# Output projection of the retention by output group, two buffers joined from halves, down weights in column halves

### What is the reference?

```python
for l in range(DEPTH):                       # DEPTH = 2
    shift, scale, gate = adaln(c, ada_mix_w[l], ada_mix_b[l])
    h = modulate(x, shift, scale)
    y = ab_mixer(h, ...) if l % 2 == 0 else retention_mixer(h, ...)
    x = layer_norm(DEEPNORM_ALPHA * x + (1.0 + gate[:, None, :]) * y, ln_mix_g[l], ln_mix_b[l])
    shift, scale, gate = adaln(c, ada_ffn_w[l], ada_ffn_b[l])
    h = modulate(x, shift, scale)
    y = hier_moe(h, moe_rg_w[l], ..., moe_w_gate[l], moe_w_up[l], moe_w_down[l])
    x = layer_norm(DEEPNORM_ALPHA * x + (1.0 + gate[:, None, :]) * y, ln_ffn_g[l], ln_ffn_b[l])

def retention_mixer(h, w_in, gn_g, w_out, cos, sin):
    ...
    y = jax.nn.silu(g) * o.reshape(b, s, RET_HEADS * RET_DV)   # 256 x 2048
    return y @ w_out                                           # 2048 x 1024

def expert_step(acc, params):                # in hier_moe, 32 experts of width 256
    wg, wu, wd, cw = params
    y = (jax.nn.silu(hf @ wg) * (hf @ wu)) @ wd
    return acc + cw[:, None] * y.astype(jnp.float32), None
```

### What was edited?

- The retention's last four parts (of 16; two loads of two) are worked off group by group: all four parts for one token tile and column half, then the next, so that each bank is signalled when its own twelve matmuls are through. The twelve parts before stay part by part.
- Vector 10's column form moves ahead of those last parts on TensorE, and ahead of the residual on VectorE; vector 11's moves from the router to behind the last parts, and to behind the modulated transposes on VectorE.
- Two of the nine places (2 and 7) are put together from halves of the two large arrays W and M, and take two transfers. The order of places changes, and in the second layer chunk 3 is loaded once eight output parts are used, chunk 4 once the last head is transposed, three quarters of chunk 5 before the projection ends.
- A down chunk holds one column half for the whole inner dimension (512 columns, 256 rows of an expert), instead of half the inner dimension with all columns. A DMA row is then 512 float32 and not 1024. The inner dimension is laid out k-major, so the products before it are written without a stride.
- In the last quad the scatter and the statistics of the first column half come before the second down chunk is used.

```diff
...
-PLACE_ORDER = ((3, 4, 0, 1, 2, 5, 8, 6, 7), (3, 4, 5, 6, 0, 1, 2, 7, 8))
+PLACE_ORDER = ((3, 4, 0, 1, 7, 5, 8, 6, 2), (3, 4, 5, 7, 6, 8, 0, 1, 2))
+MIXED = (2, 7)
...
-        places = [[at[:, D * e:D * (e + 1)] for e in range(PER_QUAD)]
-                  for at in [W[:, 4096 * j:4096 * (j + 1)] for j in range(6)] + [M[:, 12288:16384], M[:, 8192:12288]]]
+        runs = {at: [W[:, 4096 * at:4096 * (at + 1)]] for at in (0, 1, 3, 4, 5)}
+        runs |= {6: [M[:, 12288:16384]], 7: [M[:, 8192:10240], W[:, 8192:10240]], 2: [W[:, 10240:12288], M[:, 10240:12288]]}
+        places = [[run[:, D * e:D * (e + 1)] for run in runs[at] for e in range(PER_QUAD // len(runs[at]))]
+                  for at in range(PLACES - 1)]
         places.append([M[:, 5120 + D * e:5120 + D * (e + 1)] for e in range(PER_QUAD - 1)] + [gates[:, 0, :]])
 
         def pieces(l, n):
 
             if l == 0 and n < PIECED:
                 return PER_QUAD
-            return 2 if PLACE_ORDER[l][n % PLACES] == SPLIT_PLACE else 1
+            return 2 if PLACE_ORDER[l][n % PLACES] in (SPLIT_PLACE,) + MIXED else 1
...
-        wd_d = a["moe_w_down"].rearrange("l e (p k) n -> (l e) p (k n)", k=KF)
+        wd_d = a["moe_w_down"].rearrange("l e (k p) n -> (l e k) p n", k=KF)
...
+            def chunk_src(l, n):
+                i, r = n // CHUNKS, n % CHUNKS
+                four = slice(EXPERTS * l + PER_QUAD * i, EXPERTS * l + PER_QUAD * (i + 1))
+                if r < 4:
+                    return (wg_d, wu_d)[r // 2][four, :, D * (r % 2):D * (r % 2 + 1)]
+                rows = slice(KF * four.start, KF * four.stop)
+                return wd_d[rows, :, HALF * (r - 4):HALF * (r - 3)]
+
+            def load_run(at, l, n, e, count):
+
+                ld, src = chunk(l, n)[1], chunk_src(l, n)
+                rows = src.shape[0] // PER_QUAD
+                sp.dma_start(at.rearrange("p (e n) -> p e n", e=rows * count),
+                             src[rows * e:rows * (e + count)].rearrange("e p n -> p e n")).then_inc(ld, 16)
+
+            def load_three(l, n):
+                load_run(M[:, 5120:8192], l, n, 0, 3)
+
+            def load_fourth(l, n):
+                load_run(gates[:, 0, :], l, n, 3, 1)
+
             def load_chunk(l, n):
 
                 if n >= PLACES:
                     sp.wait_ge(chunk_used, LAYER_CHUNKS * l + n - PLACES + 1)
-                i, r = n // CHUNKS, n % CHUNKS
-                dst, ld, _ = chunk(l, n)
-                src = (wg_d, wu_d, wd_d)[r // 2][EXPERTS * l + PER_QUAD * i:EXPERTS * l + PER_QUAD * (i + 1),
-                                                 :, D * (r % 2):D * (r % 2 + 1)]
                 at = PLACE_ORDER[l][n % PLACES]
                 if at == SPLIT_PLACE:
-                    sp.dma_start(M[:, 5120:8192].rearrange("p (e n) -> p e n", e=3), src[0:3].rearrange("e p n -> p e n"))\
-                      .then_inc(ld, 16)
-                    sp.dma_start(dst[3], src[3]).then_inc(ld, 16)
+                    load_three(l, n)
+                    load_fourth(l, n)
                     return
-                at = W[:, 4096 * at:4096 * (at + 1)] if at < 6 else (M[:, 12288:16384], M[:, 8192:12288])[at - 6]
-                sp.dma_start(at.rearrange("p (e n) -> p e n", e=PER_QUAD), src.rearrange("e p n -> p e n")).then_inc(ld, 16)
+                each = PER_QUAD // len(runs[at])
+                for j, run in enumerate(runs[at]):
+                    load_run(run, l, n, each * j, each)
...
             load_chunk(1, 2)
+            sp.wait_ge(part_used, halves_used(2 * (RET_PARTS + 3) + 1))
+            load_chunk(1, 3)
             sp.wait_ge(ryT_ps, RH)
-            load_chunk(1, 3)
+            load_chunk(1, 4)
+            sp.wait_ge(w_lo_ready, 2 * (RET_PARTS + 7) - 4)
+            load_three(1, 5)
             sp.wait_ge(y_ps, 8)
-            for n in range(4, LAYER_CHUNKS):
-                if n == SPLIT_PLACE:
-                    sp.wait_ge(third_ps, THIRDS)
+            load_chunk(1, 6)
+            sp.wait_ge(third_ps, THIRDS)
+            load_fourth(1, 5)
+            for n in range(7, LAYER_CHUNKS):
                 load_chunk(1, n)
             load_ln(3)
             dense_loads(1)
...
                 if l == 0:
                     third(6, 6)
                     third_direct(1)
-                else:
-                    third(11, 6)
...
-                for k in range(KF):
-                    w = use_chunk(l, CHUNKS * i + 4 + k)
-                    for h in range(2):
+                for h in range(2):
+                    w = use_chunk(l, CHUNKS * i + 4 + h)
+                    for k in range(KF):
                         for e in range(PER_QUAD):
                             ins = pe.matmul(PS[SLOTS * e:SLOTS * (e + 1), DOWN[h], :],
                                             turn[b][:, P * k + SLOTS * e:P * k + SLOTS * (e + 1)],
-                                            w[e][:, HALF * h:HALF * (h + 1)], start=(k == 0), stop=(k == KF - 1))
-                        if h == 0 and k == KF - 1:
-                            ins.then_inc(down_ps, 1)
+                                            w[e][:, HALF * k:HALF * (k + 1)], start=(k == 0), stop=(k == KF - 1))
                     ins.then_inc(chunk_used, 1)
+                    if i == QUADS - 1:
+                        scatter(q, b, h)
+
             def experts(l):
                 gather(QUADS * l, 0)
                 for i in range(QUADS):
                     quad(l, i)
-                for h in range(2):
-                    scatter(QUADS * (l + 1) - 1, 1, h)
                 d = dense[l]
...
-            for j in range(2 * OUT_PARTS):
+            def out_half(j, t, h):
                 q = 2 * RET_PARTS + j
-                pe.wait_ge(w_lo_ready, q - 3)
+                tok, cut = slice(SEQ * j + P * t, SEQ * j + P * (t + 1)), slice(HALF * h, HALF * (h + 1))
+                pe.matmul(PS[:, 2 * t + h, :], yT_hi[:, tok], w_hi[q % 4][:, cut], start=(j == 0), stop=False)
+                pe.matmul(PS[:, 2 * t + h, :], yT_hi[:, tok], w_lo[q % 4][:, cut], start=False, stop=False)
+                return pe.matmul(PS[:, 2 * t + h, :], yT_lo[:, tok], w_hi[q % 4][:, cut], start=False, stop=(j == RV // P - 1))
+
+            last = 2 * OUT_PARTS - 4
+            for j in range(last):
+                pe.wait_ge(w_lo_ready, 2 * RET_PARTS + j - 3)
                 pe.wait_ge(ryT_lo, j + 1)
-                tok = [slice(SEQ * j + P * t, SEQ * j + P * (t + 1)) for t in range(TT)]
                 for t in range(TT):
                     for h in range(2):
-                        cut = slice(HALF * h, HALF * (h + 1))
-                        pe.matmul(PS[:, 2 * t + h, :], yT_hi[:, tok[t]], w_hi[q % 4][:, cut], start=(j == 0), stop=False)
-                        pe.matmul(PS[:, 2 * t + h, :], yT_hi[:, tok[t]], w_lo[q % 4][:, cut], start=False, stop=False)
-                        ins = pe.matmul(PS[:, 2 * t + h, :], yT_lo[:, tok[t]], w_hi[q % 4][:, cut], start=False,
-                                        stop=(j == RV // P - 1))
-                        if j == 2 * OUT_PARTS - 1:
-                            ins.then_inc(y_ps, 1)
-                if j < 2 * OUT_PARTS - 1:
-                    ins.then_inc(part_used, 1)
+                        ins = out_half(j, t, h)
+                ins.then_inc(part_used, 1)
                 if j % 2 and j // 2 + 3 < RH:
                     turn_y(j // 2 + 3)
             pe.wait_ge(ryT_lo, RV // P)
             third(10, 4)
+            for t in range(TT):
+                for h in range(2):
+                    for j in range(last, 2 * OUT_PARTS):
+                        if t + h == 0:
+                            pe.wait_ge(w_lo_ready, 2 * RET_PARTS + j - 3)
+                        ins = out_half(j, t, h)
+                    ins.then_inc(y_ps, 1)
+            third(11, 6)
 
 
             turn_x(3)
...
-            def gate_y(l, q):
-                for h in range(2):
-                    if h:
-                        dve.wait_ge(chunk_used, CHUNKS * (q + 1))
-                    else:
-                        dve.wait_ge(down_ps, q + 1)
-                    cut = slice(HALF * h, HALF * (h + 1))
-                    dve.tensor_tensor(y_sb[:, cut], PS[:, DOWN[h], :], gates[:, 2 * l + 1, cut], ALU.mult).then_inc(y_ready, 1)
+            def gate_y(l, q, h):
+                dve.wait_ge(chunk_used, CHUNKS * q + 5 + h)
+                cut = slice(HALF * h, HALF * (h + 1))
+                dve.tensor_tensor(y_sb[:, cut], PS[:, DOWN[h], :], gates[:, 2 * l + 1, cut], ALU.mult).then_inc(y_ready, 1)
 
             def quad(l, i):
                 q = QUADS * l + i
                 b = q % 2
                 dve.wait_ge(silu_ready, q + 1)
-                dve.tensor_tensor(act_sb.rearrange("p (k f) -> p f k", k=KF), silu_sb.rearrange("p (f k) -> p f k", k=KF),
-                                  PS[:, GU, FE:2 * FE].rearrange("p (f k) -> p f k", k=KF), ALU.mult).then_inc(act_ready, 1)
```

(28 more changed lines are left out.)

### What did one profiled run look like?

One profiled execution on the slowest core, in us unless ns is written; L12 is line 12 of the kernel. 1 busy time (PEld: TensorE's weight loads), 2 busy tenths in 40 slices (PEclk: granted clock), 3 DMA queues, 4 the chain that ended last, 5 costly groups with the idle time before them and its releaser, 6 DMA issues.

```text
span 890.9 us, 11750 instructions
## 1 busy us (share of the span) xinstructions
PE 745.3 (84%) x4896; PEld 510.6 (57%) x4896; DVE 402.7 (45%) x726; ACT 207.2 (23%) x411; POOL 112.5 (13%) x52
## 2 busy tenths in 40 slices
PE   1498889899997877877988899989689999877874
PEld 1276764475665535533666688868566666545531
DVE  5957967731111001107798987985551111011005
ACT  0025341121111101102315345554122111011100
POOL 1000231020000000303297400000020000000130
PEclk9599999999999999998999999989979999999997
DMA  9989799999999999996875798767588999999994
GB/s 343 392 305 327 241 345 372 409 408 408 409 409 409 408 410 409 408 402 203 307 267 205 259 324 299 272 225 309 206 349 338 409 408 408 409 409 409 409 409 168
DMA packets 94384, 307.72 MB, mean 345 GB/s; under 512 B 10965, under 2 KB 12022, under 8 KB 94202
## 3 DMA queue, kind: packets, MB, share of 16 engines
q1 hardware_dynamic: 92016, 306.85, 89.7%
q10 hardware_dynamic: 2314, 0.10, 0.2%
HBM read 305.89 MB, written 1.05 MB: 345 GB/s over the span
## 4 chain that ended last, share of the span: by engine, by line
PE 47%; DMA 29%; DVE 10%; POOL 6%; ACT 3%; issue 3%; SPq 1%; DVEq 0%; ACTq 0%; POOLq 0%
DMA W<-in_moe_w_gate 14%; PE PS L1071 8%; PE PS L1036 8%; DMA W<-in_moe_w_down 5%; PE PS L1046 4%; PE PS L1108 3%; PE PS L1268 3%; DMA M<-in_ada_mix_w 3%; PE PS L1345 2%; PE PS L1346 2%; PE PS L1347 2%; DMA M<-in_moe_w_gate 2%; DVE M L1457 2%; DMA gates<-in_moe_w_gate 2%; PE PS L1397 2%
## 5 line engine op out<-in xcount | busy, mean ns | idle before, releaser
L1036 PEld LDWEIGHTS PS<-M,x 128*128 128x128 f32 x512 | 123.2, 335 | 8.5 <-issue 6.3
L1036 PE MATMUL PS<-M,x 128*128 128x128 f32 x512 | 126.2, 408 | 2.0 <-DVE M L1626 2.0
L1651 DVE TENSOR_TENSOR M<-M,PS 128x256 f32<-128x256 f32 x16 | 9.7, 607 | 226.1 <-ACT M L763 226.1
L1071 PE MATMUL PS<-W,M 128*32 128x256 f32 x1344 | 84.5, 399 | 24.7 <-DMA W<-in_moe_w_gate 14.8
L1071 PEld LDWEIGHTS PS<-W,M 128*32 128x32 f32 x1344 | 46.3, 114 | 64.8 <-issue 30.7
L1418 DVE TENSOR_TENSOR w_lo<-W,w_hi 128x1024 fp32r<-128x1024 f32 x50 | 76.3, 1562 | 7.9 <-ACT w_hi L881 7.8
L1345 PE MATMUL PS<-w_hi,h_hi 128*128 128x512 f32 x176 | 70.2, 399 | 7.0 <-DVE w_lo L1418 7.0
L755 ACT ACTIVATE M<-PS,mod_c 128x128 f32<-128x128 f32 x128 | 48.2, 457 | 102.3 <-PE PS L1036 102.3
L881 ACT ACTIVATE w_hi<-W 128x1024 fp32r<-128x1024 f32 x50 | 52.1, 1059 | 79.8 <-PE PS L1347 50.0
L763 ACT ACTIVATE M<-PS 128x256 f32<-128x256 f32 x16 | 6.1, 384 | 270.9 <-PE PS L1071 270.9
L1346 PE MATMUL PS<-w_lo,h_hi 128*128 128x512 f32 x176 | 68.6, 390 | 0.0
(11 more groups left out here) (284 smaller groups left out, 1061.8 us busy)
## 6 DMA issues: line engine op xcount, KB each, us to landing
W<-in_moe_w_down SPq DMA_DIRECT2D x24, 2048.0 KB, 23.8
W<-in_moe_w_up SPq DMA_DIRECT2D x20, 2048.0 KB, 23.4
W<-in_moe_w_gate SPq DMA_DIRECT2D x19, 2048.0 KB, 24.0
W<-in_ret_w_in SPq DMA_DIRECT2D x24, 1024.0 KB, 6.3
M<-in_moe_w_gate SPq DMA_DIRECT2D x8, 2048.0 KB, 21.1
M<-in_ada_mix_w SPq DMA_DIRECT2D x31, 512.0 KB, 6.8
M<-in_ada_ffn_w SPq DMA_DIRECT2D x24, 512.0 KB, 5.8
M<-in_moe_w_up SPq DMA_DIRECT2D x6, 2048.0 KB, 23.9
```

The costliest lines, as they stand in the source:

```text
L1036: ins = pe.matmul(o, xk[:, t, k, :], sel[b][:, t].rearrange("p e s -> p (e s)"), start=(t == 0), stop=(t == TT - 1))
L1071: ins = pe.matmul(PS[SLOTS * e:SLOTS * (e + 1), GU, FE * u:FE * (u + 1)], xselT[:, k, SLOTS * e:SLOTS * (e + 1)], w[e][:, FE * kk:FE * (kk ...
```

### What were the times without the change?

| what | us |
|---|---|
| three timed runs, median (lowest to highest) | 891.9 (891.2 to 896.87) |
| the profiled execution's own time | 892.67 |
| its span in the profile | 890.9 |
| TensorE busy (share of the span) | 745.3 (84%) |
| VectorE busy | 402.7 (45%) |
| ScalarE busy | 207.2 (23%) |
| main DMA queue, share of 16 engines' span | 89.7% |
| read from HBM | 305.89 MB, 345 GB/s over the span |

### What was predicted before the run?

The DMA queue was taken to bound the kernel's end, which follows the second expert layer's first chunk use. A 7.5 us gain, perhaps 0.5 more, against 8 us lost to 2 KB rows gave 891.5 us, 8 times in 10 883.5 to 899.

### Faster or slower?

The kernel now needs 0.59% more time.

The kernel after takes 899.11 us (median of 19 runs, 895.44 to 901.95), the kernel before 893.78 us beside it (19 runs, 891.2 to 897.56). The ratio is 1.0059, with a 95% interval of 1.0045 to 1.0073: slower by about 5.3 us. The profiled execution of after took 896.03 us, one of its three fastest; its span is 894.2 us against 890.9.

The account below looks back on a forecast made before the run.

Parts of the forecast that it names:

- a gain of 7.5 to 8 us: Whole kernel: 5.5 us before the second expert layer, 1 us twice at expert layer ends, perhaps 0.5 from shorter TensorE idle.
- the gain in the retention: End of the output projection: working by group and an earlier vector 10 start the second expert layer 5.5 us earlier.
- The 2 us of gain at the ends of the two expert layers: Last quad: half the 3.67 us scatter moves ahead of the last chunk, against 0.7 us gating: 1 us twice.
- the loss by short rows: Bound stretches: 2 KB rows take 5.41 us a chunk instead of 5.13, over about 29 down chunks: 8 us lost.
- a stretch at 388 GB/s: The retention's input weights, in 2 KB rows at the same full share, against 409 GB/s; basis for the row loss.
- Its split, 4.3 us by group and 1.2 by vector 10 made earlier: Residual after the projection: first token tile's share hides behind TensorE, about 4.3 us; vector 10 finished earlier, another 1.2 us.
- The earlier loads bring nothing: Second layer's third, fourth and fifth loads: no gain by themselves, as nine chunks already fill the buffers before first use.
- If half rows cost nothing, it is 884 us: Whole kernel: the case without any loss from 2 KB rows gives 884 us; no separate chance given.
- The sum itself: Whole kernel: gain of 7.5 us, perhaps 0.5 more, against 8 us lost is nearly nothing, giving 891.5 us.

### Why was the prediction wrong?

Forecast were 891.5 us, 883.5 to 899, out of a gain of 7.5 to 8 us against a loss of 8. Measured were 899.11 us, slower than the kernel before by 0.59% (5.3 us). The balance of two parts was the right picture, and the gain in the retention came out as forecast. The 2 us of gain at the ends of the two expert layers did not come, and the loss by short rows was about 1 us larger.

**The main cause of the slower kernel: down weights in rows of 2 KB instead of 4 KB.** With the same share of the queue (1.03) it moves 401 to 402 GB/s from 680 to 860 us instead of 409. With only the rows cut, by twice as many transfers, and nothing of the computation or its order changed, the kernel before became 1.29% slower (904.8 us). With column halves brought by as many transfers as before it became 0.75% slower (901.37 us). With the down weights and the last quad as before and the rest of the change kept, the kernel took 887.14 us, a ratio of 0.9934, where the whole change gives 1.0059.

- **The step that failed: half of the last scatter moves ahead of the last chunk, 1 us in each layer.** The chunk's landing was taken as what TensorE waits for. In the new order TensorE multiplies one column half, sits out the gating (0.8 us with its delays), scatters for 2 us, and only then takes the second chunk. The work that was to hide behind the landing stands in front of the chunk, and a second gating wait follows. The profiles of the two kernels with this order show it, beside the kernel before (us):

| kernel, layer | first half's matmuls | last chunk landed | taken | last statistics | from landing |
|---|---|---|---|---|---|
| before, first | 1.92 | 401.71 | 401.75 | 407.37 | 5.66 |
| before, second | 3.61 | 875.21 | 875.25 | 880.87 | 5.66 |
| after, first | 1.97 | 406.27 | 406.73 | 411.43 | 5.16 |
| after, second | 3.24 | 877.64 | 879.53 | 884.22 | 6.58 |
| column halves alone, first | 3.57 | 407.26 | 409.11 | 413.80 | 6.54 |
| column halves alone, second | 1.97 | 883.51 | 883.78 | 888.48 | 4.97 |

Where the first half's matmuls run at full clock, the new order saves 0.5 to 0.7 us of the 1 us that was counted on. Where TensorE's clock is at its lower level (0.50) they take 1.3 to 1.6 us more, and the order loses 0.9 us. In the second layer of the kernel before they run as slowly (3.61 us), but there TensorE waits for the last chunk behind them, so it costs nothing. Over the four cases nothing is gained (5.81 us on average against 5.66), and 2 us of the forecast are gone. With both scatters put last in the kernel after it measured 896.55 us, less by 2.6, but the intervals overlap. The old order is not safe from the lower clock either: it met the last chunk's own matmuls once in that kernel and once in the one with only the rows cut, and 7.3 us passed from the landing.

- **The loss by 2 KB rows, 0.28 us a chunk and 8 us in all: right in kind, a little too small.** It was read from a stretch at 388 GB/s. In the second layer, from the first refill to the landing of the last down chunk, the four profiles with 4 KB rows need 204.9 to 205.9 us and the four with 2 KB rows 209.1 to 209.2. That is 3.9 us more on average, 4.2 in the pair of the kernel before and the one with only the rows cut, for 14 down chunks: 0.28 to 0.30 us each. In the first layer the last down chunk landed at 401.2 to 402.5 us with 4 KB rows and at 406.3 to 407.3 us in three of the four with 2 KB rows, 5.1 us later on average, where 16 chunks at 0.28 make 4.5. The fourth, at 408.73 us, had the slowest queue of all before the experts already (326 GB/s in the first 160 us). So the loss is about 9 us, not 8. The page "DMA: Bandwidth & Descriptors" of the Trainium skill, section "Why small descriptors are slow (HBM only)", names about 3 cycles of overhead for each packet, beside one for each 32 bytes. By that, 134 cycles stand for 131: an estimate of 2.3% on a down chunk, or 3.5 us over these 30 chunks. The direction agrees with this trace; the size measured here is 6% a chunk (0.30 of 5.13 us), and the measurement decides.
- **The output projection by group, 5.5 us and perhaps 0.5 from a shorter idle: right.** From the end of the projection's last matmul to the first refill it is 27.08 to 27.09 us in the four profiles by group and 32.94 to 32.97 us in the three of the old order: 5.9 us less. The last normalised tile is ready 4.6 us after that matmul instead of 9.4.
- **Its split, 4.3 us by group and 1.2 by vector 10 made earlier, is not shown as two separate gains.** With the last four parts part by part again and vector 10 still early, the kernel took 893.89 us (1.0019), and 33.40 us pass from the projection's end to the first refill: vector 10 alone brings nothing. It lets VectorE start to modulate the transposes 0.8 us sooner, but TensorE, after an idle of 6 us, is at its lower clock (0.50, 1.2 GHz): its 16 transposes take 3.68 us, and the router's matmuls behind them 4.80 us instead of 3.62, which takes the time back. By group the idle is 1.24 us, the clock stays at 1.00, and two runs of 8 transposes take 1.16 us each. The page "TensorE: Matmul & The Clock Gate" of the Trainium skill, section "What's actually happening", tells of the same two levels, and of a default that is throttled until activity lifts it; this trace agrees. The group order without an early vector 10 was not run, so what it is worth alone is open.
- **The earlier loads bring nothing: right.** With two of them late again the kernel took 887.29 us, against 887.14. Of the three earlier loads the first, of chunk 3, was not put back.
- **"If half rows cost nothing, it is 884 us": too low.** The kernel with 4 KB rows measured 887.14 us. It has not the 2 us of the tail either, and the kernel before is at 893.3 us beside it rather than at the 891.9 that the forecast began with.
- **The sum itself is off by a little.** 891.9 less 7.5 to 8 and plus 8 is 891.9 to 892.4 us, not 891.5. And 1.9 us of the distance to 899.11 are the base: the kernel before has a median of 893.78 us in the 19 runs beside it.

The parts add up in the two profiles, not in the medians. The last statistics pass of the kernel after starts 3.35 us later than before (4.1 in the first layer, 0.1 up to the projection's end, 5.85 less up to the first refill, 5.0 from there). The medians differ by 5.3 us. What the other 2 us are stays open; the profiled execution of the kernel after was one of its three fastest.

So of the change, the group order with an early vector 10 is worth 6 us. The rows cost about 9 us by the stages of the profiles, and 7 to 12 us by the times of whole kernels. The joined places, the earlier loads and the new last quad are worth nothing that shows.

### What carries over to other kernels?

Where a stage is bound by a queue at full share, look at the length of its contiguous rows before recutting its data: half rows on a third of the bytes took 2% of the whole rate here, more than the cut could give back. Before counting on work "hidden" behind a last arrival, write down the engine's own order: a step put in front of the awaited one delays it, with its wait for another engine, and hides only if that whole chain ends before the arrival. Slow stretches of the engine that the wait had covered then count too (1.3 to 1.6 us here). Finishing an accumulation bank by bank, instead of all banks together in the last step, is cheap where another engine's long chain reads the banks.

### What did the runs show of the hardware?

- The DMA share does not tell rows of 2 KB from rows of 4 KB: 1.03 for both, at 401 and 409 GB/s. The extra time is 4.2 us for 14 x 512 more packets over 16 engines, 448 on each: about 9 ns for each added packet.
- An idle of 6 to 7 us costs TensorE more than itself: 16 transposes behind it took 3.3 to 3.7 us, at a clock of 0.50 for most of them, against 2.32 us at 1.00 behind an idle of 1.24 us. With the last four parts part by part and vector 10 early, the lower clock reached into the router's matmuls as well (4.80 us instead of 3.62).
- The lower clock also came behind waits of 0.8 to 3.4 us at the end of the expert layers, in some cases and not in others: 16 matmuls of the last quad took 1.9 to 2.2 us or 3.2 to 3.6 us.
- Single executions of one kernel differ by up to 6.5 us here (895.44 to 901.95), partly before the experts: the first 160 us ran at 326 to 335 GB/s in the eight profiles. A change of 2 us in the tail can be read from a profile's stages, not from a few times.
